# Latent attention with both query turns ahead of the reciprocal, and layer 0 projections as three rounded products

## The edit

In layer 1, VectorE turns the queries of both heads before it takes the reciprocal of the step before; the tables for units, row transposes and value products are new, each step's last row transpose and last value product move into the next step, and the query projections start one position earlier. In layer 0, the modulated tokens and the weights are each split into a rounded part and a rest (F32R), and every float32 product becomes three F32R products. The constants of the projections load before the tokens are turned.

```diff
+                    act.wait_ge(h_split[b], i + 1)
                     for k in range(0, KD // 2):
-                        last = nc.scalar.activation(hT[:, k, bass.ds((i * 2 + b) * P, P)], ps[b][:, k * P:(k + 1) * P],
+                        last = nc.scalar.activation(h[b][:, k, :], ps[b][:, k * P:(k + 1) * P],
                                                     ACT.Identity, bias=shift[:, s, k:k + 1], scale=scale1[:, s, k:k + 1])
                     last.then_inc(ps_free_a[b], 1)
+                    act.wait_ge(ps_free_a[b], i + 2)
+                    act.wait_ge(ps_free_v[b], i + 2)
+                    nc.scalar.activation(hT_hi[:, :, bass.ds((i * 2 + b) * P, P)], h[b][:, :, :], ACT.Copy).then_inc(h_rounded[b], 1)
 
                 halves(act, out)
 
...
                     dve.wait_ge(ps_full[b], i + 1)
+                    dve.wait_ge(h_split[b], i + 1)
                     for k in range(KD // 2, KD):
-                        last = nc.vector.tensor_scalar(hT[:, k, bass.ds((i * 2 + b) * P, P)], ps[b][:, k * P:(k + 1) * P],
+                        last = nc.vector.tensor_scalar(h[b][:, k, :], ps[b][:, k * P:(k + 1) * P],
                                                        scale1[:, s, k:k + 1], shift[:, s, k:k + 1], ALU.mult, ALU.add)
                     last.then_inc(ps_free_v[b], 1)
+                    dve.wait_ge(h_rounded[b], i + 1)
+                    tile = bass.ds((i * 2 + b) * P, P)
+                    nc.vector.tensor_tensor(hT_lo[:, :, tile], h[b][:, :, :], hT_hi[:, :, tile], ALU.subtract).then_inc(h_split[b], 1)
 
                 halves(dve, out)
 
...
-                        sp.wait_ge(ps_full[2], 2 * i + b - 1)
+                        sp.wait_ge(w_split[b], i)
                         load(i, b)
                         store(i - 1, b)
...
+                        pe.wait_ge(w_split[b], i + 1)
                         for n, (at, size) in enumerate(N_CUTS):
                             pe.wait_ge(copied[n], 2 * i + b + 1)
                             for k in range(KD):
-                                last = nc.tensor.matmul(ps[n][:, 0:size], w[b][:, k, :], hT[:, k, at:at + size],
-                                                        start=(k == 0), stop=(k == KD - 1))
+                                nc.tensor.matmul(ps[n][:, 0:size], w_hi[b][:, k, :], hT_hi[:, k, at:at + size], start=(k == 0), stop=False)
+                                nc.tensor.matmul(ps[n][:, 0:size], w_hi[b][:, k, :], hT_lo[:, k, at:at + size], start=False, stop=False)
+                                last = nc.tensor.matmul(ps[n][:, 0:size], w_lo[b][:, k, :], hT_hi[:, k, at:at + size], start=False, stop=(k == KD - 1))
                             last.then_inc(ps_full[n], 1)
                         for n in range(2):
...
+                pe.wait_ge(wv_split, 1)
                 for t in range(NT_ALL):
                     if t < 3:
...
+                        v_out, tokens = ps[t % 3][:, 0:A_KV * A_HD], slice(t * P, (t + 1) * P)
+                        nc.tensor.matmul(v_out, hT_hi[:, k, tokens], wv_hi[:, k, :], start=(k == 0), stop=False)
+                        nc.tensor.matmul(v_out, hT_hi[:, k, tokens], wv_lo[:, k, :], start=False, stop=False)
+                        last = nc.tensor.matmul(v_out, hT_lo[:, k, tokens], wv_hi[:, k, :], start=False, stop=(k == KD - 1))
                     last.then_inc(v_full, 1)
 
             @block.scalar
...
+
+                def round_w(i, b):
+                    act.wait_ge(w_in[b], 16 * i + 16)
+                    nc.scalar.activation(w_hi[b][:, :, :], w[b][:, :, :], ACT.Copy).then_inc(w_rounded[b], 1)
+
...
+                for b in range(2):
+                    round_w(0, b)
+                with act.Fori(0, PAIRS - 1) as i:
                     for b in range(2):
-                        act.wait_ge(cos_ready[b], i + 1)
-                        for n in range(2):
-                            act.wait_ge(rot_full[n], 2 * i + b + 1)
-                            act.wait_ge(ps_full[n], 2 * i + b + 1)
-                            nc.scalar.activation(raw[b][:, n * BANK:(n + 1) * BANK], ps[n][:, :], ACT.Copy).then_inc(copied[n], 1)
-                        act.wait_ge(ps_full[2], 2 * i + b + 1)
-                        act.wait_ge(stored[b], 16 * i + 16)
-                        nc.scalar.activation(out[b][:, SEQ:TALL], ps[2][:, 0:CTX], ACT.Copy).then_inc(copied[2], 1)
+                        copies(i, b)
+                        round_w(i + 1, b)
+                act.wait_ge(wv_in, 16)
+                nc.scalar.activation(wv_hi[:, :, :], wv[:, :, :], ACT.Copy).then_inc(wv_rounded, 1)
+                for b in range(2):
+                    copies(PAIRS - 1, b)
                 for t in range(NT_ALL):
...
+
+                def rest_w(i, b):
+                    dve.wait_ge(w_rounded[b], i + 1)
+                    nc.vector.tensor_tensor(w_lo[b][:, :, :], w[b][:, :, :], w_hi[b][:, :, :], ALU.subtract).then_inc(w_split[b], 1)
+
...
+                dve.wait_ge(wv_rounded, 1)
+                nc.vector.tensor_tensor(wv_lo[:, :, :], wv[:, :, :], wv_hi[:, :, :], ALU.subtract).then_inc(wv_split, 1)
+                for b in range(2):
+                    turn(PAIRS - 1, b)
 
 
 
...
     PAIRS = B_HEADS // 2
     KQ, KV = B_QR // P, B_KVR // P
     UN, ADDS = 8, CH - 1
-    UNIT_AT = {6: (0, 0), 8: (0, 1), 9: (0, 2), 11: (0, 3), 12: (1, 0), 14: (1, 1), 15: (1, 2), 17: (1, 3)}
-    ROWS_AT = {13: 0, 19: 1}
-    MIX_AT = {6: 0, **{2 * c + 5: c for c in range(1, 8)}}
-    TAIL_AT = {0: 8, 1: 9}
+    UNIT_AT = {6: (0, 0), 9: (0, 1), 10: (0, 2), 11: (0, 3), 13: (1, 0), 14: (1, 1), 16: (1, 2), 18: (1, 3)}
+    ROWS_AT = 13
+    MIX_AT = {5: 0, 7: 1, 8: 2, 10: 3, 11: 4, 13: 5, 14: 6, 16: 7, 18: 8}
     DENOM_AT = 2
 
     with Stage(nc, "mla") as st:
@@ -1307,22 +1354,23 @@
                     nxt = s + 1 < STEPS
                     for i in range(POS):
                         chunk(s, i // 2, i % 2)
-                        if s and i in TAIL_AT:
-                            mix(s - 1, TAIL_AT[i])
+                        if s and i == 0:
+                            rows(s, 1)
+                        if nxt and i < 4:
+                            project_q(s + 1, i // 2, i % 2)
+                        if s and i == 0:
+                            mix(s - 1, CH - 1)
                         if s and i == DENOM_AT:
                             denominators(s - 1)
-                        if nxt and 1 <= i <= 4:
-                            project_q(s + 1, (i - 1) // 2, (i - 1) % 2)
+                        if i in MIX_AT:
+                            mix(s, MIX_AT[i])
                         if nxt and i in UNIT_AT:
                             unit(s + 1, *UNIT_AT[i])
-                        if i in MIX_AT:
-                            mix(s, MIX_AT[i])
-                        if nxt and i in ROWS_AT:
-                            rows(s + 1, ROWS_AT[i])
+                        if nxt and i == ROWS_AT:
+                            rows(s + 1, 0)
                     if s % 2 == 0 and s // 2 + 1 < PAIRS:
                         project_k(s // 2 + 1)
-                for c in (8, 9):
-                    mix(STEPS - 1, c)
+                mix(STEPS - 1, CH - 1)
                 denominators(STEPS - 1)
 
             @block.scalar
...
+                        if s and i == 0:
+                            row(s, 1)
+                        if nxt and i in (1, 3):
+                            copy_q(s + 1, i // 2)
+                        if nxt and i in (4, 8):
+                            round_q(s + 1, i // 8)
+                        if keys and i in (2, 5):
+                            round_k((s + 1) // 2, i // 5)
+                        if nxt and i == ROWS_AT + 1:
+                            row(s + 1, 0)
 
             @block.vector
             def _(dve):
@@ -1460,20 +1510,20 @@
                     keys = s % 2 == 1 and nxt
                     if nxt:
                         turn(z, 0)
+                        turn(z, 1)
                     if s:
                         finish(s - 1)
                     if nxt:
-                        turn(z, 1)
+                        maximum(z, 0, 0)
                         rest_q(z, 0)
-                        maximum(z, 0, 0)
-                        rest_q(z, 1)
                         maximum(z, 0, 1)
                         maximum(z, 0, 2)
+                        rest_q(z, 1)
+                        maximum(z, 0, 3)
+                        maximum(z, 1, 0)
                     if keys:
                         rest_k(z // 2, 0)
                     if nxt:
-                        maximum(z, 0, 3)
```

More of the change, by code:

```diff
@@ L329, in _, with stage_transposed @@
                         last.then_inc(used, 1)
-def stage_transposed(nc, dr, const, hT, layer):
+def stage_transposed(nc, dr, const, hT_hi, hT_lo, layer):
     with Stage(nc, f"tr{layer}") as st:
         x = [st.sb(f"x{b}", [P, D]) for b in range(2)]
```

(87 more changed lines are left out.)

## What the kernel has to compute

```python
# layer 0, per token set t = modulate(x, shift, scale)
q, k, v = jnp.split(t @ w_in, [A_Q_COLS, A_Q_COLS + A_KV_COLS], axis=-1)   # 1024 + 256 + 256 columns
...
q = apply_axial_rope(q, rope)
k = apply_axial_rope(k, rope)
...
# layer 1: 16 heads of 64 + 32 (rotary), 1024 queries, 1280 keys
s = jnp.einsum('bqhd,bkhd->bhqk', qb, kk).astype(jnp.float32) * scale
p = jax.nn.softmax(s, axis=-1).astype(vv.dtype)
o = jnp.einsum('bhqk,bkhd->bqhd', p, vv)
```

## Baseline

| what | value |
|---|---|
| time, median of 3 | 3921.26 us |
| time of the profiled execution | 3916.49 us |
| its span | 3914.6 us |
| TensorE busy over the span | 81% |
| turning and modulating ten tiles of layer 0 | from 157.8 to 186.6 us |
| of one tile: ScalarE half, VectorE half | 1.51 us, 1.37 us |
| query and key chunks of layer 0, from first to last product | from 198.7 to 390.5 us, TensorE busy 191.3 of 192.0 us |
| value part of layer 0, ten tiles | one tile each 3.45 us |
| VectorE addition 128x1024, float32 | 1226 ns |
| ScalarE 96x1280 to F32R | 1259 ns |
| latent attention, from its first exponential to its last | from 2172.5 to 2941.0 us |
| TensorE idle before units, of 2150 to 2900 us | 89.1 us, of it 52.5 us for turned queries and 36.6 us for maxima |
| granted clock, 2400 to 2500 us | 0.93 |

### Its profile

How to read it: one execution, slowest core, us unless ns; L and a number is a source line. 1 busy time by engine, 2 the same in 40 slices (tenths; PEclk the granted TensorE clock), 3 DMA queues, 4 the chain that set the end, 5 groups by cost and what they waited for, 6 DMA issues and landing times. The chain is left out here.

```text
span 3914.6 us, 37663 instructions
## 1 busy us (share of the span) xinstructions
PE 3189.4 (81%) x13602; PEld 1515.6 (39%) x13602; DVE 1131.1 (29%) x1745; ACT 763.8 (20%) x1332; POOL 673.8 (17%) x534
## 2 busy tenths in 40 slices
PE   3499799988838999996097888888897839999990
PEld 0255566654423333332053444444443413333330
DVE  0211244432350000002722444454442340000006
ACT  0100222221101111111223333333331101111112
POOL 0011000001110000001400344444452200000004
PEclk7699899989959999998598899999998959999995
DMA  9621232234219999984610000000004249999955
GB/s 385 252 70 55 56 104 97 79 125 158 86 38 393 365 391 386 357 335 156 216 35 18 9 11 11 11 11 11 10 6 155 91 179 387 385 380 391 371 196 191
DMA packets 180552, 681.38 MB, mean 174 GB/s; under 512 B 40944, under 2 KB 67824, under 8 KB 157648
## 3 DMA queue, kind: packets, MB, share of 16 engines
q1 hardware_dynamic: 149696, 607.60, 40.2%
q0 software_dynamic: 13104, 37.76, 2.7%
q10 hardware_dynamic: 17584, 33.77, 2.4%
HBM read 588.00 MB, written 106.27 MB: 177 GB/s over the span
## 5 line engine op out<-in xcount | busy, mean ns | idle before, releaser
L2013 PE MATMUL moe_ps_g<-moe_wgu,moe_xT 128*64 128x512 f32 x3456 | 790.7, 600 | 11.8 <-DMA moe_wgu<-in_moe_w_up 9.6
L2013 PEld LDWEIGHTS moe_ps_g<-moe_wgu,moe_xT 128*64 128x64 f32 x3456 | 240.5, 138 | 466.4 <-issue 463.4
L2036 PE MATMUL moe_ps_y<-moe_wd,moe_aT 128*64 128x512 f32 x1728 | 391.8, 595 | 1.0 <-DVE moe_aT L2147 1.0
L1190 POOL TENSOR_TENSOR mla_acc<-mla_acc,mla_probs 128x512 f32<-128x512 f32 x256 | 325.2, 1280 | 243.2 <-ACT mla_probs L1379 242.4
L1379 ACT ACTIVATE mla_probs<-mla_ps_b 128x512 f32<-128x512 f32 x320 | 189.8, 596 | 385.9 <-PE mla_ps_b L1275 376.7
L2147 DVE COPY moe_aT<-moe_ps_a 128x256 f32<-128x256 f32 x108 | 45.9, 425 | 754.5 <-PE moe_ps_a L2023 754.5
L1436 DVE TENSOR_REDUCE mla_top<-mla_ps_a 128x1 f32<-128x1280 f32 x128 | 190.9, 1491 | 180.2 <-PE mla_ps_a L1249 180.2
L1977 POOL DMA_INDIRECT moe_rows<-scratch_h,ff_tokens x55 | 54.7, 994 | 1081.8 <-PE moe_ps_x L2000 1057.2
L2036 PEld LDWEIGHTS moe_ps_y<-moe_wd,moe_aT 128*64 128x64 f32 x1728 | 119.4, 137 | 224.1 <-issue 216.4
L1249 PE MATMUL mla_ps_a<-mla_k_hi,mla_q_hi 96*128 96x512 f32 (+1 forms) x384 | 110.1, 398 | 96.9 <-DVE mla_q_raw L1418 54.8
L1282 PE MATMUL mla_ps_o<-mla_probs,mla_v_all 128*64 128x512 f32 x640 | 187.8, 669 | 0.0
(11 more groups left out here) (258 smaller groups left out, 3705.2 us busy)
## 6 DMA issues: line engine op xcount, KB each, us to landing
moe_wgu<-in_moe_w_gate SPq DMA_DIRECT2D x64, 2048.0 KB, 12.6
moe_wgu<-in_moe_w_up SPq DMA_DIRECT2D x64, 2048.0 KB, 17.5
moe_wd<-in_moe_w_down SPq DMA_DIRECT2D x64, 2048.0 KB, 13.3
mods_w<-in_ada_w SPq DMA_DIRECT2D x24, 2048.0 KB, 27.7
scratch_y<-moe_y ACTq DMA_DIRECT2D x216, 128.0 KB, 7.6
scratch_y<-wat_zeros SPq DMA_DIRECT2D x14, 1024.0 KB, 4.3
scratch_y<-wat_zeros SPq DMA_DIRECT2D x26, 512.0 KB, 2.7
out_x<-scratch_x SPq DMA_DIRECT2D x18, 512.0 KB, 4.7
```

The costliest lines, as they stand in the source:

```text
L1190: nc.gpsimd.tensor_tensor(sum_at[:, :], sum_at[:, :], probs[:, here, j, :], ALU.add).then_inc(added[j], 1)
L2013: last = nc.tensor.matmul(ps_g[n % 2][s * UNIT:(s + 1) * UNIT, :], xT[m % 2][:, k, at:at + UNIT], wgu[b][:, :, k, s * HALF:(s + 1) * HALF] ...
L2036: last = nc.tensor.matmul(ps_y[s * UNIT:(s + 1) * UNIT, (n % 2) * BANK:(n % 2 + 1) * BANK], aT[n % 2][:, j, s_a * UNIT:(s_a + 1) * UNIT], ...
```

## Expected

The prediction took TensorE, working or waiting for VectorE, to bound both places. From 3921 us it took 82 us gained in the latent attention and added 29 us lost in layer 0: 3868 us, range 3840 to 3898 us.

## Measured

The kernel now needs 3.1% less time.

The kernel after took 3797.72 us (median of four runs, 3795.84 to 3801.33) against 3920.17 us (median of four) before: ratio 0.9688, 95% interval 0.9671 to 0.9705.

A forecast was written before the change was run, and what follows sets the result against it.

The forecast's parts named there:

- -82 us in the latent attention: Latent attention: shorter waits and a steadier clock, less new waits, gain 5.5 us a step, 82 us over 15 steps.
- +29 us in layer 0: Layer 0: value part, modulating and splitting the first weights cost more than query and key chunks gain; 29 us lost.
- the wait before the first unit of each step, and the fall of the clock behind it: Latent attention: first unit waits 3.89 us, then about 6.5 us at half clock cost some 3 more; about 7 us a step.
- The wait is the reciprocal between the two turns: Latent attention: the 3.36 us reciprocal and its multiplication between the query turns cause the first unit's wait; the change removes them.
- the later second unit hides most of the displaced reciprocal: Latent attention: the second unit comes three positions later, hiding most of the reciprocal's delay; up to 1 us new wait remains.
- The waits for maxima, less the key rests: Latent attention: waits for maxima, 36.6 us in all, shrink by perhaps half, 1.2 us a step; key rests take back 0.7.
- New waits: Latent attention: up to 1 us at the second unit, another 1 us a step for value products closely following their exponentials.
- a 256-column product costs about 0.22 us, bound by its weight load: Layer 0: three weight loads take 0.65 us, so three 256-column F32R products cost 0.65 us against 0.43 us in float32.
- 19 us of loss: Layer 0 value part: 80 float32 products become 240 of 0.22 us, losing about 19 us.
- The query and key chunks: Layer 0: with two 512 cuts and one of 256, these chunks gain about 4 us in all.
- The price of splitting: Layer 0: modulating takes 3.9 us a tile instead of 2.8, 11 us lost; splitting the first weights adds 2.5 us.

## Afterwards

### Why the prediction was right in direction and wrong in size

The forecast was 3868 us as -82 us in the latent attention and +29 us in layer 0. Measured were -99 us for the attention alone (3823.3 us with only that part) and -26 us for layer 0 on top of it (3797.7 us). Of the 70 us that were missed, layer 0 makes up some 55 us, and 48 us of these are one term, the price of a 256-column product: 480 of them at 0.12 us instead of 0.22 us.

- **The main cause of the gain: the wait before the first unit of each step, and the fall of the clock behind it (named correctly).** In 14 of 15 steps TensorE stood 3.5 or 3.9 us for the turned queries of the second head and then worked at a lower clock, granted 0.51 to 0.76 over the next 7 us. The stretch behind one wait of 3.9 us, before:

```profile
2436.00:2443.00 7.00, 6.73 (x15) 2.26 (x15) 2.90 (x4) 1.23 (x2) 1.17 (x1) 0.52 0.00 0
```

With only the query projections one position earlier and the first value product ahead of that unit, the waits for turned queries fell from 52.5 to 9.1 us, the granted clock over the attention rose from 0.95 to 0.99, and the kernel took 3850.0 us, 73 us less. With all of the attention's change idle time fell from 82.1 to 10.7 us and busy time from 686.4 to 662.1 us. Of the idle time 52.5 us were these waits, and they are gone; the other 29.6 us were waits for maxima, which shrank by 21 us, a second and smaller cause. The page "TensorE: Matmul & The Clock Gate" of the Trainium skill, section "What's actually happening", says that the throttled state is the default and activity releases it. The traces agree in kind: behind the waits the clock fell to its lower level, 1.2 GHz, and where the units no longer wait it stayed at 2.4 GHz (granted 1.00). The length of one wait did not decide it: in the kernel of 3850.0 us, behind equal waits of 1.3 us, it fell in three steps of seven.
- **"The wait is the reciprocal between the two turns" (half right).** The reciprocal did stand in the chain, but taking it out was not what paid. With only the turn order changed the kernel took 3929.4 us, 7 us slower, since the displaced reciprocal brought 2.1 us of wait to the second unit and the clock still fell. With the new tables and the old turn order it took 3838.6 us. The order is worth 15 us once all the new tables are in place. The prediction did say that the later second unit hides most of the displaced reciprocal; it gave the tables no part in the wait before the first unit, which with them fell from 52.5 to 18.3 us although the reciprocal stood where it had been.
- **Size of the attention's term: 5.5 us a step forecast, 6.4 measured (95.7 / 15); its parts missed in both directions.** The wait and the fall of the clock were put at 7 us a step, of it 3 us for the clock. The waits came to 3.5 us on average (52.5 / 15), and the clock gave back only 24.3 us of busy time, 1.6 us a step, though records of busy time also hide short waits. The waits for maxima, less the key rests, were to shrink by 0.5 us a step and shrank by 1.4 us (21 / 15). New waits were put at 1 us for the second unit and 1 us for the value products that closely follow their exponentials. The trace shows about a quarter of a microsecond for the first and one wait of 0.7 us in all for the second. So the near agreement in the sum is partly luck.
- **Layer 0: "a 256-column product costs about 0.22 us, bound by its weight load" (wrong; this step failed).** It costs 0.12 us. The forecast divided the record of a unit's three weight loads, 0.65 us, by three. The trace of before had the answer a few lines on, in the unit's products and the product behind them:

```profile
2402.18 0.73 PE L1249 MATMUL mla_ps_a<-mla_k_hi,mla_q_hi 96*128 96x512 f32 x3
...
2402.76 0.40 PE L1273 MATMUL mla_ps_b<-mla_q_hi,mla_k_hi 97*128 97x512 f32 x1
```

From start to start these are 0.58 us for 512, 512 and 256 columns, so 0.58 - 2 x 0.235 = 0.11 us for the last. The last load ran under the product before it. The page "TensorE: Matmul & The Clock Gate" of the Trainium skill, section "LDWEIGHTS (loading the stationary operand)", has columns / 1.2 in ns for a weight load; the estimate from it for 128 columns is 107 ns, below the recorded 190 ns and below the measured distance of 120 ns. With 0.12 us the value part takes 240 x 0.12 = 28.8 us, 29.2 measured, a gain of 5.5 us where 19 us of loss were forecast. The query and key chunks take per k two cuts of 3 x 0.227 us and one of 3 x 0.12 us, 1.72 us where float32 needed 2.15 us; 80 times that and the rotations (10 x 1.72 us) make 155 us, and 156.9 us were measured: 34.9 us gained, where 4 us were forecast (the forecast's own prices add up to 7 us and not to 4: 80 x (2 x 0.155 - 0.22)).
- **The price of splitting (right).** A token tile takes 3.9 us as forecast (VectorE half, ScalarE rounding of 1.06 us, VectorE subtraction of 1.23 us in a chain), 12.1 us in all against 11 us. The first weights take 2.5 us from the start of their rounding to the first product, as forecast; with the constants loaded earlier the net is 1.8 us.

### What to carry to other kernels

Where a lower clock follows each wait, a move that shortens the wait can be worth more than its length (here 43 us of waits gave 73 us), and a move that only shifts it two positions on is worth nothing: look for the work that can be put in front of the waiting instruction before reordering the engine it waits for. Price a matmul by the distance between the starts of matmuls, to the next one behind the group, and never by the records of its weight loads. A float32 product split into three rounded ones pays where TensorE sets the pace, at 512 columns (0.68 against 0.86 us) and at 256 (0.36 against 0.43 us), as long as the splitting has engines with time to spare; ahead of the first product it had none, and cost 14 us here.

### What the runs showed of the hardware

- Weight loads overlap each other: records of 0.19 us that start 0.12 us apart. With two products of the value part exchanged, so that no two neighbours in a group hold the same weights, the distance stayed 0.12 us.
- Several short waits can lower the clock as one long wait does. With only the turn order changed, behind 0.9, 2.1 and 0.9 us of wait within 10 us, it went down to 0.57. Behind single waits of 1.3 us it stayed at 1.00 in 13 of 14 steps with all new tables and the old turn order; with only the first-unit moves, which leave more short waits for maxima, it stayed at 1.00 in four of seven.
- A VectorE addition of two SBUF operands, 32x512, took 1.75 us at 2412.79 us of the kernel after, begun 0.06 us behind a GpSimd addition of 1.27 us, and 0.68 us at 2458.77 us, where the GpSimd addition began at 2459.28. The page "SBUF — State Buffer" of the Trainium skill, section "SBUF: two separate sides", describes the port pair that both share as an exclusive lock, held for a whole instruction; the trace agrees in kind: where VectorE began second its addition lasted 1.07 us longer, and where it began first it did not.
- When both begin almost at once, either can come out first, and a wait of TensorE can hang on it. With all new tables but the first-unit moves, the addition that TensorE waits for began within 0.02 us of a GpSimd addition in 14 steps: it took 0.68 us in seven of them and 1.80 us in the other seven, and TensorE waited 1.15 or 2.26 us.
